# A fused encoder layer in float32: two weight slots opened at other steps, values and attention output in other places, and early parts of the keys' weights

### What does this kernel compute?

```python
h = rmsnorm(x, attn_norm[l])
proj = h @ w_in[l]
q, k, v, xr, yr = jnp.split(proj, ...)
...
attn = probs(qb[..., 0, :], k1) - lam * probs(qb[..., 1, :], k2)
return jnp.einsum('bhqk,bkhe->bqhe', attn.astype(v.dtype), v)
...
o_attn = (rmsnorm(o_attn, da_subln[l]) * (1.0 - lam_init)).reshape(b, s, ATTN_WIDTH)
h_rnn = rg_lru_branch(xr, ...)
o_rnn = rmsnorm(h_rnn * jax.nn.gelu(yr), rnn_out_norm[l])
x = x + jnp.concatenate([o_attn, o_rnn], axis=-1) @ w_out[l]
x = x + memory_cross_attention(rmsnorm(x, xattn_norm[l]), mem, ...)
g, u = jnp.split(rmsnorm(x, ffn_norm[l]) @ w_gate_up[l], 2, axis=-1)
x = x + (jax.nn.silu(g) * u) @ w_down[l]
```

### Which lines change?

Four things change. R11 opens at the fourth attention transpose (chunk AT_C[3] + 1) and R12 at the sum for the recurrent norm (RSS_C); both opened after the second oT transpose (OT_C[1] + 1). To free their bytes, v, aT and os lie at 4, 0 and 2 KB of the work area and no longer at 32.75, 40.75 and 42.75. The waits that guard these places move: v0 is copied out of PSUM after the k1 transposes have read tok, the first residual step waits for the second oT transpose, the memory keys wait for the second product with v. And w_hi and w_lo of the first two chunks of k0 and of k1 are made 7 and 3 chunks sooner in the order of ScalarE and VectorE.

```diff
--- before.py
+++ after.py
@@ -131,6 +131,14 @@
 JOINT = [4 + _j % 2 for _j in range(PAIRS)]
 
 
+EARLY = {AT["k0", 0]: FIRST["q0"] + 1, AT["k0", 1]: FIRST["q0"] + 2, AT["k1", 0]: AT["k1", 0] - 3, AT["k1", 1]: AT["k1", 0] - 2}
+
+
+def split_at(c):
+
+    return [w for w in sorted(WIDE_AT) if EARLY.get(w, w) == c]
+
+
 XSS_C = LAST["xr0"] + 2
 OWN_C = XSS_C + 2
 X_C = {AT["xr0", i]: i for i in range(KC)}
@@ -190,7 +198,7 @@
           "R13": WORK + 4, "R14": WORK + 64.875, "R15": WORK + 72.875, "R16": WORK + 48.875,
           "W0": 12.875, "W1": 20.875, **{f"X{n}": 28.875 + 8 * n for n in range(4)}}
 OPENS = {**{f"R{n}": -1 for n in (0, 1, 2, 3, 4, 5, 6, 7, 10, 14, 15)}, "R8": LAST["xr0"] + 6, "R9": LAST["xr0"] + 6,
-         "R16": GATE_C[1] + HALF, "R11": OT_C[1] + 1, "R12": OT_C[1] + 1, "R13": XQ_C + 2,
+         "R16": GATE_C[1] + HALF, "R11": AT_C[3] + 1, "R12": RSS_C, "R13": XQ_C + 2,
          **{n: LAST["xv"] for n in ("W0", "W1", "X0", "X1", "X2", "X3")}}
 HALVED = [("xr0", 0), ("xr1", 0), ("xr0", 1), ("d1", KF // KT // 2 - 1)]
 
@@ -355,9 +363,9 @@
         x_sqs = work(40.875, "x_sqs", [P, KD, S])
 
 
-        oT, v, key_sq = work(28.75, "oT", [P, KD, T]), work(32.75, "v", [P, TB, NB]), work(32.75, "key_sq", [P, TB, NB])
-        lg, aT = work(36.75, "lg", [P, 2, 2, S]), work(40.75, "aT", [P, 2, 2, TB, T])
-        os, y_sq = work(42.75, "os", [P, 2, 2 * P]), work(42.75, "y_sq", [P, RT, T])
+        oT, v, key_sq = work(28.75, "oT", [P, KD, T]), work(4, "v", [P, TB, NB]), work(32.75, "key_sq", [P, TB, NB])
+        lg, aT = work(36.75, "lg", [P, 2, 2, S]), work(0, "aT", [P, 2, 2, TB, T])
+        os, y_sq = work(2, "os", [P, 2, 2 * P]), work(42.75, "y_sq", [P, RT, T])
 
 
         hT, gate = work(12, "hT", [P, KF, T]), work(23, "gate", [P, 2, 4 * T])
@@ -471,10 +479,14 @@
 
                         b, r = AUX[("gate", RT - 1)]
                         sp.wait_ge(aux_done[b], r + 1)
-                    if slot in ("R11", "R12"):
-
-                        b, r = AUX[("ot", 1)]
+                    if slot == "R11":
+
+                        b, r = AUX[("at", 3)]
                         sp.wait_ge(aux_done[b], r + 1)
+                        sp.wait_ge(tok_normed, 2)
+                    if slot == "R12":
+
+                        sp.wait_ge(y_summed, 2)
                     if slot == "R13":
 
                         b, r = AUX[("xs",)]
@@ -1129,14 +1141,16 @@
                         square_tok(f"k{i}")
                     if c == LAST[f"yr{i}"] + LEAD:
                         to_accs(f"yr{i}", dc(C_R2)[0:T])
-                    if c == LAST[f"v{i}"] + LEAD:
+                    if c == (LAST["v1"] + LEAD if i else KT_C[1] + LEAD + 1):
                         if i == 0:
 
-                            act.wait_ge(h_ready, 2)
+                            for u in range(2):
+                                read(("kt", 1, u))
                         else:
                             read(("pv", 0))
                         rows(f"v{i}", v, "x")
                 if c == LAST["xk"] + LEAD:
+                    read(("pv", 1))
                     to_tok("xk", "mem")
                 if c == LAST["xk"] + LEAD + 1:
                     square_tok("xk")
@@ -1202,13 +1216,15 @@
 
             before = {n: c for c, n in WIDE_AT.items()}
             for c in range(END):
-                if c in WIDE_AT and c > 0:
-                    n = WIDE_AT[c]
-                    act.wait_ge(loaded[LOADED[c][0]], LOADED[c][1])
+                for w in split_at(c):
+                    n = WIDE_AT[w]
+                    if n == 0:
+                        continue
+                    act.wait_ge(loaded[LOADED[w][0]], LOADED[w][1])
                     if n >= RING:
 
                         act.wait_ge(w_used, before[n - RING] + 1)
-                    act.activation(w_hi[:, n % RING], raw_of(c), ACT.Copy).then_inc(hi_ready, KT)
+                    act.activation(w_hi[:, n % RING], raw_of(w), ACT.Copy).then_inc(hi_ready, KT)
                 if c and c in X_C:
                     act.wait_ge(x_in[X_LOAD_OF[X_C[c]]], 16)
                     split_input(X_C[c], pair(srcT, X_C[c]), x_hi, "attn_norm")
@@ -1502,7 +1518,8 @@
                 at = slice(4 * j, 4 * j + 4)
                 if n == 0:
 
-                    dve.wait_ge(w_used, LAST["q1"] + 1)
+                    b, r = AUX[("ot", 1)]
+                    dve.wait_ge(aux_done[b], r + 1)
                     b, r = AUX[("r2", 3)]
                     dve.wait_ge(aux_free[b], r + 1)
                 if n == 4:
@@ -1574,10 +1591,12 @@
                         dve.wait_ge(hi_ready, k + 1)
                         dve.tensor_tensor(lo_tile(0, k), raw_tile(0, k), w_hi[:, 0, k].bitcast(F32), ALU.subtract).then_inc(lo_ready, 1)
                         split_tile(k, srcT[:, k, :], x_hi, x_lo, "attn_norm")
-                elif c in WIDE_AT:
-                    n = WIDE_AT[c]
+                for w in split_at(c):
+                    n = WIDE_AT[w]
+                    if n == 0:
+                        continue
                     dve.wait_ge(hi_ready, KT * (n + 1))
-                    dve.tensor_tensor(lo_of(c), raw_of(c), w_hi[:, n % RING].bitcast(F32), ALU.subtract).then_inc(lo_ready, KT)
+                    dve.tensor_tensor(lo_of(w), raw_of(w), w_hi[:, n % RING].bitcast(F32), ALU.subtract).then_inc(lo_ready, KT)
                 if c and c in X_C:
                     split_input(X_C[c], pair(srcT, X_C[c]), x_hi, x_lo, "attn_norm")
                 steps(c)
```

### Where does the old version spend its time?

The page is one execution under the profiler, slowest core; times in us unless marked ns, Lnnn a source line. Parts: engine busy times, 40 slices in busy tenths (PEclk is TensorE's granted clock), DMA queues, the critical chain, the costliest instruction groups (busy, mean ns, idle before and its releaser), DMA issues.

```text
span 620.0 us, 6239 instructions; the slowest of 8 cores (616.8 to 620.0 us)
## 1 busy us (share of the span) xinstructions
PE 529.7 (85%) x2462; PEld 277.5 (45%) x2462; DVE 181.6 (29%) x284; ACT 186.4 (30%) x311; POOL 57.8 (9%) x71
## 2 busy tenths in 40 slices
PE   4999899999999999999999998677577666786755
PEld 3876566666675665555634443122122121232211
DVE  3594627558644882344130000000000000000000
ACT  4571757674636672333121111000000010000000
POOL 1114003011401330022020000000000000000000
PEclk9999999999999999999999999999999999989999
DMA  8999999999877799999999999999999999999995
GB/s 231 336 329 343 331 332 310 336 338 335 282 227 263 244 336 346 328 335 343 342 337 332 317 336 341 354 327 336 320 342 350 337 318 344 327 343 349 341 317 186
DMA packets 29525, 198.71 MB, mean 320 GB/s; under 512 B 3336, under 2 KB 4232, under 8 KB 6328
## 3 DMA queue, kind: packets, MB, share of 16 engines
q1 hardware_dynamic: 28080, 195.31, 93.6%
q0 software_dynamic: 752, 2.27, 1.4%
q10 hardware_dynamic: 664, 0.73, 0.4%
HBM read 197.38 MB, written 0.92 MB: 320 GB/s over the span
## 4 chain that ended last, share of the span: by engine, by line
PE 44%; DMA 37%; ACT 2%; issue 1%; DVE 1%; POOL 1%; SPq 0%; ACTq 0%; DVEq 0%
DMA raw_R<-in_w_gate_up 26%; PE acc L715 19%; PE acc L703 7%; PE acc L704 6%; PE acc L705 6%; DMA raw_R<-in_w_down 5%; DMA raw_X<-in_w_down 5%; PE acc L728 1%; PE aux L734 1%; PE aux L815 1%; POOL sq L568 1%; ACT w_hi L1211 0%; PE aux L745 0%; DVE w_lo_R L1580 0%; PE aux L807 0%
## 5 line engine op out<-in xcount | busy, mean ns | idle before, releaser
L715 PE MATMUL acc<-raw_R,x2T 128*64 128x512 f32 x544 | 126.4, 600 | 33.3 <-DMA raw_R<-in_w_gate_up 33.3
L703 PE MATMUL acc<-w_hi,xT 128*128 128x512 f32 x252 | 102.8, 408 | 1.9 <-DVE w_lo_R L1580 1.8
L1580 DVE TENSOR_TENSOR w_lo_R<-raw_R,w_hi 128x1024 fp32r<-128x1024 f32 x63 | 77.8, 1249 | 73.7 <-ACT w_hi L1211 73.7
L704 PE MATMUL acc<-w_lo_R,xT 128*128 128x512 f32 x252 | 98.8, 392 | 0.0
L705 PE MATMUL acc<-w_hi,xT 128*128 128x512 f32 x252 | 98.5, 391 | 0.0
L715 PEld LDWEIGHTS acc<-raw_R,x2T 128*64 128x64 f32 x544 | 35.9, 136 | 113.1 <-issue 69.7
L1554 DVE TENSOR_TENSOR hT<-gate,acc 128x256 f32<-128x256 f32 x11 | 4.6, 421 | 229.4 <-ACT gate L1185 229.4
L1211 ACT ACTIVATE w_hi<-raw_R 128x1024 fp32r<-128x1024 f32 x63 | 64.6, 1050 | 13.3 <-DMA raw_R<-in_w_in 6.9
L1180 ACT ACTIVATE accs<-acc,rs 128x512 f32<-128x512 f32 x22 | 15.1, 687 | 148.8 <-PE acc L715 143.4
L703 PEld LDWEIGHTS acc<-w_hi,xT 128*128 128x128 f32 x252 | 47.4, 188 | 25.6 <-issue 13.0
L705 PEld LDWEIGHTS acc<-w_hi,xT 128*128 128x128 f32 x252 | 47.3, 188 | 10.5
(11 more groups left out here) (209 smaller groups left out, 416.1 us busy)
## 6 DMA issues: line engine op xcount, KB each, us to landing
raw_R<-in_w_gate_up SPq DMA_DIRECT2D x64, 1024.0 KB, 32.9
raw_R<-in_w_in SPq DMA_DIRECT2D x37, 1024.0 KB, 24.6
raw_R<-in_w_out SPq DMA_DIRECT2D x16, 1024.0 KB, 9.7
raw_X<-in_w_gate_up SPq DMA_DIRECT2D x16, 1024.0 KB, 34.9
raw_R<-in_w_down SPq DMA_DIRECT2D x16, 1024.0 KB, 33.5
raw_W<-in_w_gate_up SPq DMA_DIRECT2D x8, 1024.0 KB, 33.8
raw_R<-in_xk_w SPq DMA_DIRECT2D x4, 1024.0 KB, 5.5
raw_R<-in_xv_w SPq DMA_DIRECT2D x4, 1024.0 KB, 12.5
```

Source lines behind the costliest of these rows:

```text
L703: pe.matmul(to, x_h, hi[:, k, :], start=first, stop=False)
L704: pe.matmul(to, x_h, lo[:, k, :], start=False, stop=False)
L715: mm = pe.matmul(bank(g)[k * T:(k + 1) * T, :], stationary(g, tiles[n]), raw_of(c)[:, k, :], start=i == 0, stop=n >= len(tiles) - KT)
L1580: dve.tensor_tensor(lo_of(c), raw_of(c), w_hi[:, n % RING].bitcast(F32), ALU.subtract).then_inc(lo_ready, KT)
```

### What were the times without the change?

| | before |
|---|---|
| time, median of 3 | 626.28 us (623.34 to 626.46) |
| the profiled execution | 621.92 us, span 620.0 us |
| PE, PEld busy | 529.7 us (85%), 277.5 us |
| DVE, ACT, POOL busy | 181.6, 186.4, 57.8 us |
| moved by DMA | 198.71 MB, mean 320 GB/s |
| chain that ended last | PE 44%, DMA 37% of the span |

### Faster or slower?

Change in run time: +0.6%.

The changed kernel took 627.13 us in the median where the kernel before took 623.75 us (20 executions each): the ratio is 1.006 with a 95% interval of 1.0046 to 1.0073, so it is slower by 0.6%. (In some executions of either kernel a die ran at a lower granted clock and took some 20 to 40 us longer; such executions count in the medians of this document and not in its ratios and mean spans.) The forecast was 619.8 us.

What follows compares the result with a forecast made beforehand. The prediction took TensorE, with DMA nearly full, to bound the kernel until 380 us and weight DMA after that. Its terms, 3.1 + 1.9 + 1.8 = 6.8 us, took 626.3 to 619.5 us; it predicted 619.8 us, range 615.5 to 625.

Steps and rivals of the forecast that it cites:

- should remove TensorE's 1.8 us of waits for w_lo: Early w_hi of the first key chunks, before the gate work, was to end these waits and return slots up to 1.8 us sooner.
- The rival: Early load or v0's new wait delays scan and attention work, stalling TensorE 5 us net: about 631 us; slower given 0.04.
- ScalarE, held in order by the early load: One way to the slower case: ScalarE delays scan and attention work, TensorE stalls 5 us net; slower given 0.04.
- the new wait of v0: Other way to the slower case: v0 waits for the kT transposes, TensorE stalls 5 us net; slower given 0.04.
- From 220 us on hardly any DMA time is lost, so what is regained in that stretch moves the end: Of 15.5 us unused DMA time from 150 to about 220 us, any part regained was to shorten the whole run.
- the backlog that the prediction read at 240 us: Transfers issued near 240 us landed some 12.5 us later, twice what the two slots make up, so the backlog survives.
- The terms of 3.1 and 1.9 us for the two slots: R12, opened about 159 us, was to give 3.1 us; R11, opened at 209 us, 1.9 us of unused DMA time.

### Why was the prediction wrong?

The kernel was forecast to go from 626.3 to 619.8 us, by 5.0 us from two weight slots opened early and 1.8 us from key chunks converted early. It went from 623.75 to 627.13 us, a ratio of 1.006 (1.0046 to 1.0073).

**The main cause: two conversions placed ahead of a norm step, with a load that had not landed.** The change has ScalarE and VectorE convert the first two chunks of k0 (the first keys' weights) seven chunks sooner in their fixed order. There the 1 MB that they need lands at about 56.4 us, later than the engines get there, and the norm factors of x stand behind them in VectorE's order. Those factors came 4.6 us later (60.73 and not 56.14 us on the core looked at closely). In the profiled execution TensorE then stood idle for 1.6 to 4.6 us on the eight cores, and on seven of them its granted clock fell; on the core looked at it was 0.50, 1.2 GHz, from 62 to 70 us, and the same matmuls took 9.75 us in place of 5.31 us. Where six more slots open after the last xv chunk, near 301 us in the kernel before, TensorE was 2.6 to 8.5 us late. Four kernels show the cause from both sides: with the k0 chunks alone put early on the kernel before, the ratio was 1.010 (1.0059 to 1.0142, from three executions) and the mean span of the cores rose by 6.6 us; with them alone taken back out of the change it was 0.999 (0.9976 to 1.0004); with no chunk early 0.9993 (0.9974 to 1.0012); and with them early but behind the norm step 0.9989 (0.9967 to 1.0012). So it is not the work of the conversions (2.1 us of ScalarE, 2.4 us of VectorE), but their place before a load's landing and ahead of a short critical step. (The Trainium skill, "Trainium Architecture — The Big Picture", Inside one NeuronCore, says that each engine has its own instruction stream and that engines meet only through semaphores. The trace agrees: VectorE waited 5.74 us for ScalarE's w_hi, and took the sums of x, which TensorE had finished at about 56.0 us, only at 60.55 us, behind the two w_lo in its own stream.)

**The step that failed: "should remove TensorE's 1.8 us of waits for w_lo".** It counted what the conversions free later and not what they hold up where they now stand: 3.9 us of a new wait for the norm factors on that core, and 4.4 us more of lower clock. The profile of the kernel before had the warning: the norm step was VectorE's at 55.95 us, TensorE needed it at 57.71 us, and the w_in loads took 24.6 us from issue to landing in the median, so that a load used seven chunks sooner was not to be taken as there. The 1.8 us were also read too large. They were two waits, 1.05 us for the first k0 chunk and 0.76 us for k0's chunk 6, which the change does not convert sooner. With the k0 chunks behind the norm step the first was gone and the second stood at 1.0 us, and a new wait of 1.8 us for the gate weights took the place of what was won.

**The rival was seen, but weighed too low.** The prediction named "ScalarE, held in order by the early load" as the way to a slower kernel, for 5 us net and 631 us, and gave slower a chance of 0.04. The holding up is what happened, for 3.4 us net (623.75 to 627.13 us); what it held up was VectorE and the norm factors of x, and not the scan and attention work that the prediction named. The other way that it named, the new wait of v0, cost nothing that shows: with the slots and places alone the ratio was 0.9993. When the load lands was not looked up, and that the clock can fall with the stall was not in it.

**The second step that failed: "From 220 us on hardly any DMA time is lost, so what is regained in that stretch moves the end".** It is true of the kernel before and not of one whose DMA is ahead. Opening two of the slots early releases only the loads up to the old opening sooner; from the third quarter of xv on, the same chunk of TensorE releases the same load. The next point where DMA has to wait for TensorE is at 301 us, where six more slots open after the last xv chunk. Before, 9.4 us passed there from issue to landing in the mean of the cores; in the changed kernel, whose DMA engines ran nearly dry there, 7.3 us; with the slots opened early and nothing converted early 7.6 us. So the backlog that the prediction read at 240 us was still alive at 301 us, but it was only some 2 us above the empty queue. The terms of 3.1 and 1.9 us for the two slots measured 1.7 us together before 230 us by the busy share of the DMA engines, 2.5 us by the bytes moved, and 1.4 us (0.9 us by the bytes) were lost again between 295 and 312 us. At the end the mean span of the cores was 0.8 us shorter, and the time of the slowest core moved by a ratio of 0.9993, no change that can be told from none.

**What held.** TensorE sets the pace until about 380 us and DMA after that, in both kernels. The moved places and their guard waits cost nothing that the runs can tell: with them and the slots alone the time was as before. The slots seem to have softened the delay: with the k0 chunks alone put early on the kernel before, the cores of the profiled execution were 6.0 us longer in the mean than those of the kernel before, in the changed kernel 2.9 us, though the slots of 301 us opened 6.0 and 6.2 us late. These are single executions, not all from one chip.

**What stays open.** Why less than the 5.0 us was regained before 230 us was not tried, and how much of it is lost again is not settled. The stall and the lower clock were not taken apart by a run: what the clock adds is read from the trace, and of the eight cores only the one with the shortest wait kept the full clock. Nor were the load's late landing and the 2.4 us of VectorE's work ahead of the norm step: moving the conversions behind it took away both.

### What carries over to other kernels?

Moving work earlier in an engine's fixed order moves its waits earlier too: look up when its inputs land and which short steps stand behind it, and put it behind those steps. Opening a buffer sooner helps a stream only up to the next place where the stream waits for the consumer anyway, so follow the backlog to that place before counting the gain. And where the metric is the slowest core, read the spans of all cores: on one chip two cores at a lower clock set the time of both kernels, 629.34 and 629.35 us, and hid that the k0 chunks put early made the other six 5.3 us longer (616.5 to 621.8 us).

### What was not expected of the hardware?

A stall of TensorE of 3.9 us went with some 10 us at a granted clock of one half (an estimate from windows of 2 us), and the matmuls in it took 4.4 us longer than before, so that the clock cost about as much again as the stall. In the profiled runs with the k0 chunks early, stalls of 1.6 to 6.4 us went with mean clocks of 0.83 to 0.96 over 50 to 90 us in nearly every core. One core had a stall of 1.6 us and kept 1.00, another one with 1.6 us had 0.91.
